# Moving sixteen DRAM-to-DRAM state copies from projection and attention to the merge and output products

## The diff under test

SyncE issues no copies any more, and neither does ScalarE in prompt attention. ScalarE issues one copy in each of the eight merge steps (the K buffers) and one in each of the eight output steps (the V buffers), right behind the high part of the weights. The final wait of SyncE is unchanged.

```diff
@@ block.sync @@
-            def shift(b):
-                sp.dma_start(kds_v[b, 0:PAST - DS], sk_v[b, DS:PAST]).then_inc(cpy, 16)
-                sp.dma_start(vds_v[b, 0:PAST - DS], sv_v[b, DS:PAST]).then_inc(cpy, 16)
             for n in range(12):
...
-                if n % 2 and n >= 3:
-                    shift(blk - 1)
@@ block.scalar, prompt attention @@
-                    if n in COPIES:
-                        e, b = COPIES.index(n) % 2, 5 + COPIES.index(n) // 2
-                        act.dma_start((kds_v, vds_v)[e][b, 0:PAST - DS], (sk_v, sv_v)[e][b, DS:PAST]).then_inc(cpy, 16)
...
-            COPIES = (1, 6, 11, 16, 20, 24)
@@ block.scalar, merge and output @@
+            def shift(e, b):
+                act.dma_start((kds_v, vds_v)[e][b, 0:PAST - DS], (sk_v, sv_v)[e][b, DS:PAST]).then_inc(cpy, 16)
             for m in range(8):
                 w_hi(18 + m, (18 + m) % 4)
+                shift(0, m)
                 if m < 6:
                     gates_sigmoid(m + 2)
                 hi(M2[:, 0, m], tmpM[:, m % 2], mt_ok, m + 1, mh_ok)
             for m in range(8):
                 w_hi(26 + m, (26 + m) % 4)
+                shift(1, m)
                 act.wait_ge(h_ok, m + 1)
```

## The program it belongs to

```python
z = rmsnorm(x, norm1_g) @ w_in            # q, k, v of both branches, forget gate, two merge gates
of = fox_prompt(...)  / fox_sample(...)   # forgetting attention
od = dsw_prompt(...)  / dsw_sample(...)   # dilated sliding-window attention
m = sigmoid(ga) * (of @ w_o_fox) + sigmoid(gb) * (od @ w_o_dsw)
h = x + m @ w_out
u = rmsnorm(h, norm2_g)
y = h + (silu(u @ w_gate) * (u @ w_up)) @ w_down
# the updated window buffers are outputs too:
kb = concatenate([buf_k, k_new], axis=1); vb = concatenate([buf_v, v_new], axis=1)
new_k_dsw_s, new_v_dsw_s = kb[:, -L:], vb[:, -L:]      # L = 1024, 8 sequences, 512 columns
```

## Baseline

| what | value |
|---|---|
| time, median of 3 (lowest, highest) | 1031.61 us (1030.29, 1032.79) |
| the profiled execution: its own time | 1030.05 us |
| its span in the profile | 1028.4 us |
| TensorE busy | 995.5 us (97%) |
| VectorE, ScalarE, GpSimd busy | 499.6, 370.9, 106.1 us |
| moved by DMA | 172.10 MB, mean 167 GB/s |
| merge products begin | 516.4 us |
| output products begin | 564.8 us |
| copies issued by SyncE | 10, from 40.4 us |
| copies issued by ScalarE | 6, from 202.9 to 286.1 us |

### Its profile

One profiled execution on the slowest core, in us unless ns is written; L12 is line 12 of the kernel. 1 busy time (PEld: TensorE's weight loads), 2 busy tenths in 40 slices (PEclk: granted clock), 3 DMA queues, 4 the chain that ended last, 5 costly groups with the idle time before them and its releaser, 6 DMA issues.

```text
span 1028.4 us, 22220 instructions
## 1 busy us (share of the span) xinstructions
PE 995.5 (97%) x9050; PEld 883.8 (86%) x9050; DVE 499.6 (49%) x1034; ACT 370.9 (36%) x664; POOL 106.1 (10%) x173
## 2 busy tenths in 40 slices
PE   5999999989999999999999999999999999999998
PEld 4787777866666777777799999999999999999997
DVE  4346991476674434344366445445555454422221
ACT  7544441455553433333354334222222322211211
POOL 3320010121008222220010000000000000000000
PEclk8999999999999999999999999999999999999999
DMA  6866796443736998989755222233223321233321
GB/s 227 295 210 246 281 335 200 147 164 103 283 126 214 316 309 297 314 306 328 220 180 144 82 75 70 83 96 88 82 82 90 94 82 41 61 103 95 111 82 34
DMA packets 153392, 172.10 MB, mean 167 GB/s; under 512 B 11640, under 2 KB 117032, under 8 KB 152416
## 3 DMA queue, kind: packets, MB, share of 16 engines
q1 hardware_dynamic: 141776, 149.78, 44.7%
q10 hardware_dynamic: 6560, 15.03, 4.3%
q0 software_dynamic: 4976, 6.17, 1.9%
HBM read 161.74 MB, written 42.63 MB: 199 GB/s over the span
## 4 chain that ended last, share of the span: by engine, by line
PE 81%; DVE 9%; ACT 7%; issue 3%; DMA 0%; ACTq 0%; SPq 0%; DVEq 0%
PE bank L1239 41%; PE bank L1285 9%; PE bank L1381 6%; PE bank L1467 5%; PE bank L1572 4%; PE bank L1483 3%; ACT buffer L710 3%; PE bank L1521 2%; DVE buffer L1019 2%; PE bank L1500 1%; DVE wqkv_split L875 1%; DVE buffer L1005 1%; ACT w_split L660 1%; PE bank L1279 1%; PE bank L1622 1%
## 5 line engine op out<-in xcount | busy, mean ns | idle before, releaser
L1239 PE MATMUL bank<-x_split,w_split 128*128 128x272 f32 x2064 | 259.7, 288 | 0.7 <-DVE w_split L992 0.7
L1239 PEld LDWEIGHTS bank<-x_split,w_split 128*128 128x128 f32 x2064 | 259.4, 189 | 0.9 <-DVE w_split L992 0.9
L1285 PE MATMUL bank<-wqkv_split,x_split 128*128 128x512 f32 x576 | 140.6, 402 | 9.0 <-DVE wqkv_split L875 9.0
L1285 PEld LDWEIGHTS bank<-wqkv_split,x_split 128*128 128x128 f32 x576 | 108.7, 191 | 36.2 <-issue 9.8
L1239 PE MATMUL bank<-h_split,wd_split 128*128 128x272 f32 x1056 | 134.1, 288 | 0.0
L1239 PEld LDWEIGHTS bank<-h_split,wd_split 128*128 128x128 f32 x1056 | 132.8, 188 | 0.1
L1381 PE MATMUL bank<-x_split,w_split 128*128 128x272 f32 x720 | 128.9, 307 | 0.0
L992 DVE TENSOR_TENSOR w_split<-buffer,w_split 128x1024 fp32r<-128x1024 f32 x75 | 92.3, 1231 | 63.8 <-ACT w_split L660 61.5
L1381 PEld LDWEIGHTS bank<-x_split,w_split 128*128 128x128 f32 x720 | 97.8, 189 | 18.6 <-issue 16.4
L660 ACT CAST w_split<-buffer 128x1024 fp32r<-128x1024 f32 x75 | 78.5, 1046 | 37.8 <-PE bank L1239 18.5
L875 DVE TENSOR_TENSOR wd_split<-buffer,wd_split 128x1408 fp32r<-128x1408 f32 x16 | 26.0, 1626 | 92.1 <-ACT wd_split L823 92.1
(11 more groups left out here) (206 smaller groups left out, 1127.1 us busy)
## 6 DMA issues: line engine op xcount, KB each, us to landing
buffer<-in_cache_k_fox SPq DMA_DIRECT2D x64, 256.0 KB, 6.2
buffer<-in_cache_v_fox SPq DMA_DIRECT2D x64, 256.0 KB
buffer<-in_w_in SPq DMA_DIRECT2D x12, 1024.0 KB, 6.1
buffer<-in_w_down SPq DMA_DIRECT2D x16, 704.0 KB, 4.7
buffer<-in_w_gate SPq DMA_DIRECT2D x22, 512.0 KB
buffer<-in_w_up SPq DMA_DIRECT2D x22, 512.0 KB
buffer<-in_state_k_dsw SPq DMA_DIRECT2D x40, 256.0 KB, 4.7
buffer<-in_state_v_dsw SPq DMA_DIRECT2D x40, 256.0 KB
```

The costliest lines, as they stand in the source:

```text
L1239: x = mm(banks[hf][:, 0:HALF], w(a, e), src[:, b, k, hf * HALF:(hf + 1) * HALF], start=(first and n == 0 and e == 0), stop=(last and n == ...
L1285: x = mm(bank[t][:, :], x_tile(a, 4 * kh + k, t), WQs[:, kh, b, k, :], start=(kh == 0 and n == 0 and k == 0), stop=(kh == 1 and n == 2 and ...
```

## Expected

TensorE was taken to bound merge and output; the sum gave 15 us of idle, of which 10 to 12 us was likeliest, less a gain of 1 to 2 us: 1041 us, range 1029 to 1055 us.

## On the chip

Slower: a run takes 2.0% more time than it did.

With the sixteen copies in the merge and output steps the kernel takes 1052.65 us (median of 4 runs, 1049.55 to 1054.46), against 1031.61 us before: ratio 1.0201, 95% interval 1.0173 to 1.023. The profiled execution took 1049.55 us, with a span of 1047.8 us against 1028.4; it is the shortest of the four, as the profiled execution before (1030.05 us) was shorter than any of its three timed runs. The instructions are the same but for where the copies are issued.

A forecast was written before the change was run, and what follows sets the result against it.

The forecast's parts named there:

- The capacity sum: Merge and output, first copy to last weights split: fifteen copies 88 us, twelve weight blocks 21, two down-projection blocks 4: 113 us.
- the 94 us there: Merge and output: time between the first copy and the last weights split, which must hold 113 us of transfers.
- 4 us that the buffers hide: Merge and output: the ring of four and the double-buffered halves hide some 4 us of late transfers.
- 25 us of blocks: Merge and output: twelve weight blocks (21 us) and two down-projection blocks (4 us), added to the fifteen copies.
- 10 to 12 us of idle TensorE: Merge and output: likeliest idle time of TensorE, below the 15 us of the sum, less the gain.
- The gain of 1 to 2 us in attention: Prompt attention: six ScalarE issues of 0.52 us removed where the chain visits, 1 to 2 us; SyncE's ten in projection nothing.
- The sum gave 15 us: Merge and output: TensorE idle for 15 us if copies are served at least equally with the weights.
- the throttling: Merge and output: ScalarE issues each copy only after splitting a weight block; the last may trail into SwiGLU, share 0.27.
- large pieces hold the weights up: Merge and output: copies move in far larger pieces than the 512-byte weight rows, so they were expected to delay the weights.

## Looking back

### Why the prediction was right in its cause and wrong in its size

The kernel became 21 us slower (1052.65 against 1031.61 us); 9 us were forecast (1041 us, range 1029 to 1055).

- **The main cause, shown.** Full-sized copies beside the weights ask for more time of the DMA engines than the steps have. In a merge step the engines have 6.06 us. A copy of 2.09 MB takes all sixteen of them for 5.7 us and a 512 KB weight block for 1.8 us. The excess grows from step to step until the blocks come later than the ring of four slots can hide; the eighth merge product is the first to wait. With three quarters of each copy (1536 KB, the rest left out) at the same places the kernel took 1031.89 us, and with four rows of each 1031.47 us: no loss. With the whole copies the waits of TensorE for late blocks sum to 12.2 us in the profile, and TensorE's slower products behind them to 4.7 us.
- **The capacity sum has the right order.** The prediction added up the engine time of the copies and blocks up to the last weights split in merge and output, and set it against the 94 us there plus 4 us that the buffers hide. With the copy's time on its busiest engine, from the traces:

| version | copy, us | 15 copies + 25 us of blocks | over 98 us | new waits of TensorE | time |
|---|---|---|---|---|---|
| three quarters of each copy | 4.1 | 87 | none | none | 1031.89 |
| the change | 5.7 | 111 | 13 | 12.2 | 1052.65 |
| 6 KB pieces on sixteen engines | 5.8 | 112 | 14 | 13.2 | 1051.96 |
| 2 KB pieces, on fifteen engines | 6.1 | 116 | 18 | 9.3 | 1047.08 |
| 6 KB pieces on ten engines | 8.1 | 146 | 48 | 38 to 39 | 1082.31 |

It tells the versions that lose from the one that does not, and gives the waits within 1 us for two of them. For 2 KB pieces it gives twice the waits measured, so it is a guide and no law. (The 4 us for the two down-projection blocks in it are 4.9 us at the rate used for the other blocks.)

- **The step that failed: the loss was put down as idle time alone.** The forecast was 10 to 12 us of idle TensorE, less a gain. The idle time came out at 12.2 us. What the sum had no term for is the clock: after waits of 5.2 and 4.7 us TensorE's granted clock was 0.56 and 0.50 in the next 6 us, and the product there took 8.91 and 8.44 us instead of about 6.2 and 6.4. That is 4.7 us which no sum of transfers contains. After a wait of 2.25 us the product took the usual 6.23 us.
- **The gain of 1 to 2 us in attention was not there.** With the copies cut to four rows, nothing but the removal was left, and the kernel took 1031.47 us against 1031.83 (ratio 0.999 to 1.0009). The merge products began at 516.46 us after and at 516.38 us before. An issue of 0.52 us on an engine that the chain visits had slack enough.
- **The idle time was near for a doubtful reason.** The sum gave 15 us, and the prediction took 10 to 12 because ScalarE, which issues a copy only after splitting a block, throttles the copies, and the last ones trail into SwiGLU. But a copy took 5.7 us and not 5.9, and with that the sum gives 12 to 13 us without any discount. No run shows the throttling; that 10 to 12 lay near 12.2 us is in part luck.
- **That large pieces hold the weights up, as the prediction expected, is so but is not the main cause.** From 528 to 558 us the copies held 88.9% of the DMA engines, and the weights moved 1.07 MB instead of 2.51. Pieces of 2 KB gave the weights 2.05 MB, and the kernel still took 1047.08 us: ScalarE's own issues then took up to 4.1 us. Pieces of 6 KB on sixteen engines left the time at 1051.96 us. The Trainium skill, "DMA: Bandwidth & Descriptors", section "Queues, rings and completion order", says that each engine goes round the queues with work and takes a group of descriptors from one before it turns to the next. The runs agree in that the two queues did not get equal bytes: with 2 KB pieces 4037 packets of copies went beside 4084 of weights in 30 us, with four times the bytes, and with the large ones 208 beside 2154, about one piece for ten weight rows, with nine times the bytes. How many go in one turn, no run shows.
- **What stays open.** Whether the copies could trail harmlessly if weights were served first was not tried, nor were 2 KB pieces on all sixteen engines. So it is shown that the volume decides, but not that no order of service could have hidden it.

Waits of 12.2 us and 4.7 us at the lower clock make 16.9 us of the 19.4 us between the two profiles. Of the rest, 1.5 us are a first merge product at clock 0.72, before any copy was issued; the profiles with shorter or fewer copies have it too, at the time of before, so it is no part of the loss (without it the profiles differ by 17.9 us, and 1049.55 us is 17.9 us above the median before). About 1 us is not placed. The profile of the kernel after is also its shortest execution (1049.55 us); where the other 3 us up to the median went, no trace shows.

### What to carry to other kernels

Before background transfers are moved beside a stage that seems to have idle DMA, add up the engine time per step: the transfer's bytes at the full rate plus what the stage already loads, against the step's length, and carry the excess forward against what the buffers hide. Here nothing was lost below the sum, even with the engines full for 50 us (share 1.04). Above it half to nearly all of the excess came back as waits of TensorE (12.2 us of 13, 9.3 of 18, 38 of 48), and TensorE's lower clock behind the long waits came on top, 4.7 us for the change. So put down a term for the clock wherever TensorE is expected to wait about 5 us at a time. Count the engines that a transfer really uses: pieces of 6 KB in transfers with an outer dimension of 170 used ten engines, and the kernel took 30 us more than with 160.

### What the hardware showed that was not expected

- A transfer with 170 pieces in its outer dimension ran on ten DMA engines and one with 510 on fifteen; the DMA share stood at 0.6 while other transfers waited, and the kernel took 1082.31 us instead of 1051.96.
- Per byte, the DRAM-to-DRAM copies cost nearly the same in pieces of 65,280 bytes (2.86 us, 22.8 GB/s per engine), 6,144 (0.272 us with sixteen engines at work, 22.6 GB/s) and 2,048 (0.089 us, 23.0 GB/s). With ten engines at work a piece of 6,144 took 0.237 us, 25.9 GB/s per engine.
- With much waiting in a queue, the issue itself lasted: up to 24 us on SyncE for a down-projection block, up to 4.1 us on ScalarE for 510 pieces of 2 KB (0.83 us at the least), against 0.5 us for a contiguous copy. That a full queue is the reason is inferred.
